# A transformer layer's schedule: loads reordered, Fourier mixing among the projections, output projection inside attention, prompt feed-forward first

## What was changed

Loads: the token blocks are loaded in quarters, block 0 at once, blocks 1 and 2 on GpSimd's queue behind the first weights, and each block is normalised, quarter by quarter, just ahead of its own projection. The four later modulation pieces move from the projections into attention, as 16 quarters. Projection runs on four banks, and the cast, the cosine product and the Fourier fold move to GpSimd. The Fourier matmuls stand between the units, the value tiles behind them, on one pair of banks. In attention, bank 7 is shared by transposes, modulation quarters and the output projection and sums of squares of blocks 2 and 0. Gate and up of the prompt block for the first three chunks run at attention's end; block 1's output projection comes after it. The diff, cut to its core:

```diff
-        order = [mb for mb in order if mb[0] < 2] + [mb for mb in order if mb[0] >= 2]
...
+        T_FOLD, T_UH, T_U, T_POS, T_PR, T_V = 8, 13, 14, (23, 25), 27, 45
+        v_order = (8, 9, 10, 11) + tuple(range(8))
...
+            for t in range(T_V + 13):
+                if t in (4, 8):
+                    sumsq1(t // 4)
+                if t < NU:
+                    project(t)
+                if is_qk(t - 1):
+                    mean_square(t - 1)
+                if is_rope(t - 3):
+                    rotate(t - 3)
+                if t == T_UH:
+                    fourier_halves()
+                if T_U <= t < T_U + 8:
+                    fourier_channels(t - T_U)
+                if t in T_POS:
+                    fourier_positions(T_POS.index(t))
+                if T_PR <= t < T_PR + 2:
+                    fourier_prompt(2 * (t - T_PR))
+                    fourier_prompt(2 * (t - T_PR) + 1)
+                if T_V <= t < T_V + 12:
+                    values(t - T_V)
...
+            def values(n):
+                i = v_order[n]
+                if n == 0:
...
+                else:
+                    h.wait_ge(v_eva, n)
+                    h.wait_ge(v_evd, n)
+                for k in range(8):
+                    h.matmul(bank(6, 256), hT[:, k, i * 128:(i + 1) * 128], win_slots[0][:, k, 256:512], start=(k == 0), stop=(k == 7))
+                for k in range(8):
+                    ins = h.matmul(bank(7), hT[:, k, i * 128:(i + 1) * 128], win_slots[1][:, k, :], start=(k == 0), stop=(k == 7))
+                ins.then_inc(v_mm, 1)
...
             for t in range(ATT_STEPS):
                 if t < NA:
                     scores(t)
                 if t < NSTEP:
                     for u in av_at[t]:
                         weighted_values(u)
+                if t in tr_step:
+                    transposes(tr_step.index(t))
+                if t in ada_step:
+                    ada_quarter(ada_step.index(t))
+                for part in range(3):
+                    if t - part in op_step:
+                        out_proj(op_step.index(t - part), part)
+                    if t - part in ss_step:
+                        sumsq2_all(ss_step.index(t - part), part)
+                if t in (NSTEP, NSTEP + 4):
+                    early_gate((t - NSTEP) // 4)
+                    early_up((t - NSTEP) // 4)
...
+            def cast_and_cos(u):
...
+                if b < 2:
+                    if w >= 2:
+                        h.wait_ge(rot_mm, w - 1)
+                    h.tensor_copy(out=qnb_r[w % 2], in_=qn_r[w % 2]).then_inc(cast_ok, 1)
...
+                    h.tensor_tensor(out=t1_r[w % 2], in0=qn_r[w % 2], in1=cosT[:, b * 512:(b + 1) * 512], op=ALU.mult).then_inc(t1_ok, 1)
...
             load_win(0)
+            for q in range(4):
+                h.dma_start(out=x[1][:, 2 * q:2 * q + 2, :], in_=xT[:, 1, 2 * q:2 * q + 2, :]).then_inc(d_x[1][q], 16)
+            h.dma_start(out=ropeT, in_=c_rope).then_inc(d_rope, 16)
+            for q in range(4):
+                h.dma_start(out=x[2][:, 2 * q:2 * q + 2, :], in_=xT[:, 2, 2 * q:2 * q + 2, :]).then_inc(d_x[2][q], 16)
             load_win(1)
             load_win(2)
...
             h.dma_start(out=cbf[:], in_=c_bf).then_inc(d_cbf, 16)
-            h.dma_start(out=lamb[:], in_=lamv.partition_broadcast(128)).then_inc(d_lamb, 16)
-            h.dma_start(out=x[0], in_=xT[:, 0]).then_inc(d_x[0], 16)
-            h.wait_ge(d_wa0[5], 16)
-            h.dma_start(out=x[1], in_=xT[:, 1]).then_inc(d_x[1], 16)
-            h.dma_start(out=x[2], in_=xT[:, 2]).then_inc(d_x[2], 16)
+            for q in range(4):
+                h.dma_start(out=x[0][:, 2 * q:2 * q + 2, :], in_=xT[:, 0, 2 * q:2 * q + 2, :]).then_inc(d_x[0][q], 16)
```

More of the change, by code:

```diff
@@ L209, in build_nc @@
[L209 to L227, removed]
@@ L282, in build_nc @@
[L282 to L299, removed]
@@ L301, in kp_no @@
-        def kp_no(u):
-            return sum(1 for x_ in range(6, u) if order[x_][1] == 2 and order[x_][0] >= 8)
-        def last_unit(g):
-            return max(u for u in range(42) if order[u][0] // 4 == g)
+        s_eps, s_cexp, s_pre = sem("s_eps"), sem("s_cexp"), sem("s_pre")
+        ada_mm, ada_ev, s_G = sem("ada_mm"), sem("ada_ev"), sem("s_G")
+        sq1_ok, ss1_mm, ln1_ok, rs1_ok = sem("sq1_ok"), sem("ss1_mm"), sem("ln1_ok"), sem("rs1_ok")
+        xn_ok, h_d, h_a = sem("xn_ok"), sem("h_d"), sem("h_a")
@@ new lines, in build_nc, with unit @@
+        si_ok, uT_ok, dn_mm, y_ok = sem("si_ok"), sem("uT_ok"), sem("dn_mm"), sem("y_ok")
+        order = [(m, b) for b in range(3) for m in range(4)] + [(m, b) for m in range(4, 14) for b in range(3)]
+        NU = len(order)
+        xf_no = [sum(1 for m, b in order[:u] if m < 2) for u in range(NU)]
+        qk_no = [sum(1 for m, b in order[:u] if m >= 2) for u in range(NU)]
+        rope_no = [sum(1 for m, b in order[:u] if m >= 2 and b < 2) for u in range(NU)]
+        def unit(t):
+            return order[t] + (t,) if 0 <= t < NU else (0, 0, -1)
@@ new lines, in is_qk, with is_rope, kst_unit, h_count @@
+        def is_qk(t):
+            return 0 <= t < NU and order[t][0] >= 2
+        def is_rope(t):
+            return is_qk(t) and order[t][1] < 2
+        def last_unit(g):
+            return max(u for u in range(NU) if order[u][0] // 4 == g)
+        def kst_unit(hh):
+            return order.index((8 + hh, 2))
+        pj_banks = (0, 1, 2, 4)
+        h_dve = [(0, 1, 2, 3, 4), (1, 3), (1, 3)]
+        h_act = [(5, 6, 7), (0, 2, 4, 5, 6, 7), (0, 2, 4, 5, 6, 7)]
+        def h_count(parts, b, k):
+            return sum(len(p) for p in parts[:b]) + sum(1 for c_ in parts[b] if c_ <= k)
@@ new lines, in build_nc @@
+        b7_next = 0
+        while n_tr < NG or n_op < 18:
+            if t >= b7_next:
+                blk = 2 if n_op < 9 else 0
+                if n_tr < NG and t >= end_step[n_tr] + TR_AFTER:
+                    tr_step[n_tr] = t
+                    b7_users.append(("tr", n_tr))
+                    n_tr += 1
+                    b7_next = t + 2
+                elif n_ada < 16 and t >= 4 + 5 * n_ada:
+                    ada_step[n_ada] = t
+                    b7_users.append(("ada", n_ada))
+                    n_ada += 1
+                    b7_next = t + 2
+                elif n_op < 18 and n_ada == 16 and n_tr > mix_of[blk] and t >= tr_step[mix_of[blk]] + 2:
+                    if n_op % 9 == 8 and t < op_step[n_op - n_op // 9 - 1] + 5:
+                        t += 1
+                        continue
+                    if n_op % 9 == 8:
+                        ss_step[n_op // 9] = t
+                        b7_users.append(("ss", n_op // 9))
+                    else:
+                        op_step[n_op - n_op // 9] = t
+                        b7_users.append(("op", n_op - n_op // 9))
+                    b7_next = t + (5 if n_op % 9 == 8 else 3)
+                    n_op += 1
+            t += 1
@@ L394, in sumsq1 @@
             def sumsq1(b):
[L395 to L398, removed]
+                if b > 0:
+                    h.wait_ge(ada_ev, 2)
+                for q in range(4):
+                    h.wait_ge(sq1_ok, 4 * b + q + 1)
+                    for k in (2 * q, 2 * q + 1):
+                        ins = h.matmul(bank(ss1_bank(b)), ones_bf, sq1[:, k, :], start=(k == 0), stop=(k == 7))
+                    ins.then_inc(ss1_mm, 1)
             h.wait_ge(d_cbf, 16)
@@ new lines, in pe_program, with project @@
+            ada_part(0, wa0[4:8], d_wa0[4:8], 7)
+            def project(u):
+                m, b = order[u]
+                g, mc = m // 4, m % 4
+                h.wait_ge(d_win[g % 3], 16 * (1 + g // 3))
+                if u == 0:
+                    h.wait_ge(ln1_ok, 1)
+                if u >= 4 and order[u - 4][0] < 2:
+                    h.wait_ge(xf_cp, xf_no[u - 4] + 1)
+                if u >= 4 and order[u - 4][0] >= 2:
+                    h.wait_ge(qn_ok, qk_no[u - 4] + 1)
+                for k in range(8):
+                    if u in (0, 4, 8):
+                        if k in h_dve[b]:
+                            h.wait_ge(h_d, h_count(h_dve, b, k))
+                        else:
+                            h.wait_ge(h_a, h_count(h_act, b, k))
+                    ins = h.matmul(bank(pj_banks[u % 4]), win_slots[g % 3][:, k, mc * 128:(mc + 1) * 128], hT[:, k, b * 512:(b + 1) * 512],
+                                   start=(k == 0), stop=(k == 7))
+                ins.then_inc(pj_mm, 1)
@@ new lines, in mean_square, with rotate @@
+            def mean_square(u):
+                v = qk_no[u]
+                h.wait_ge(sq_ok, v + 1)
+                if v > 0:
+                    h.wait_ge(ln_ok, v)
+                h.matmul(bank(3), blk64, sq_r[v % 2], start=True, stop=True).then_inc(ms_mm, 1)
+            def rotate(u):
+                w = rope_no[u]
+                h.wait_ge(cast_ok, w + 1)
+                if w > 0:
```

(197 more changed lines are left out.)

982 lines of the change are left out of this document (477 added, 505 removed).

## The computation

```python
def trunk_layer(x, cond, lp, layer_idx, rope, k_ctx, v_ctx):
    shift1, scale1, gate1, shift2, scale2, gate2 = ada_modulation(cond, w_ada, b_ada)  # silu(cond) @ w_ada + b_ada
    h = rmsnorm(x, n1) * (1 + scale1) + shift1
    proj = h @ w_in
    xf, q, k, v = jnp.split(proj, [D_FOURIER, D_FOURIER + D_QK, D_FOURIER + 2 * D_QK], axis=-1)
    q = rmsnorm(q.reshape(B, S, N_DIFF_HEADS, 2, DIFF_HEAD_DIM), qg)...   # k and v alike, v without the norm
    if rope is not None:                                                  # sample tokens only
        q = apply_axial_rope(q, *rope); k = apply_axial_rope(k, *rope)
    if k_ctx is not None:                                                 # sample tokens also see 512 cached keys
        k_all = jnp.concatenate([k, k_ctx], axis=2); v_all = jnp.concatenate([v, v_ctx], axis=2)
    o = diff_attention(q, k_all, v_all, lam)     # softmax(q1 k1) - lam * softmax(q2 k2), times v
    o = rmsnorm(o, subg) * (1.0 - lam_init)
    mix = jnp.concatenate([fourier_mix(xf), o], axis=-1) @ w_out
    x = x + gate1 * mix
    h2 = rmsnorm(x, n2) * (1 + scale2) + shift2
    x = x + gate2 * conv_glu(h2, w_gate, w_up, conv_w, conv_b, w_down)    # 3-tap conv on the gate, silu, times up
    return x, k, v
```

## The kernel as it stood

| | |
|---|---|
| time, median of 3 runs | 861.33 us (860.66 to 862.68) |
| the profiled execution: time / span of its slowest core | 862.54 us / 861.5 us |
| busy: PE / DVE / ACT / POOL | 719.2 / 408.0 / 376.5 / 45.8 us |
| mean granted TensorE clock, core 6 | 0.931 |
| first projection matmul (L442) | 84.2 us |
| first value matmul (L463) | 212.8 us |
| attention's chain begins (L759) | 264.4 us |
| first output projection matmul (L585) | 455.2 us |
| first gate matmul on the chain (L606) | 519.9 us |
| first down matmul (L644) | 744.6 us |

### One profiled run, no edit

How to read it: one execution, slowest core, us unless ns; L and a number is a source line. 1 busy time by engine, 2 the same in 40 slices (tenths; PEclk the granted TensorE clock), 3 DMA queues, 4 the chain that set the end, 5 groups by cost and what they waited for, 6 DMA issues and landing times.

```text
span 861.5 us, 12989 instructions; the slowest of 8 cores (848.7 to 861.5 us)
## 1 busy us (share of the span) xinstructions
PE 719.2 (83%) x4522; PEld 352.3 (41%) x4522; DVE 408.0 (47%) x706; ACT 376.5 (44%) x492; POOL 45.8 (5%) x88
## 2 busy tenths in 40 slices
PE   0314988787988788889968987999999999999998
PEld 0201333332545455555543433444444444444443
DVE  0224466566242676655553675555555555411111
ACT  0235576666127867889962544333333333200000
POOL 2000001100000000000002000100000000000000
PEclk9757999888989888999998999999999999999999
DMA  9998137961165000000007131333332311433111
GB/s 171 193 248 140 68 67 115 160 126 40 47 111 99 2 2 1 2 1 2 2 2 126 21 68 25 50 53 55 57 56 50 49 33 35 80 87 91 62 49 62
DMA packets 23998, 58.27 MB, mean 68 GB/s; under 512 B 5120, under 2 KB 8704, under 8 KB 22528
## 3 DMA queue, kind: packets, MB, share of 16 engines
q0 software_dynamic: 15040, 38.80, 27.9%
q1 hardware_dynamic: 8896, 18.64, 6.4%
HBM read 86.79 MB, written 9.44 MB: 112 GB/s over the span
## 4 chain that ended last, share of the span: by engine, by line
PE 61%; ACT 11%; DVE 11%; DMA 8%; issue 8%; POOL 0%; ACTq 0%; DVEq 0%; POOLq 0%; SPq 0%
PE ps_all L644 13%; PE ps_all L606 13%; PE ps_all L615 13%; DMA arena<-w_ada 6%; PE ps_all L544 6%; ACT arena L759 5%; PE ps_all L585 3%; PE ps_all L532 3%; PE ps_all L465 3%; PE ps_all L442 3%; DMA arena<-xT 2%; ACT arena L697 2%; DVE arena L914 2%; PE ps_all L463 1%; DVE arena L1014 1%
## 5 line engine op out<-in xcount | busy, mean ns | idle before, releaser
L759 ACT ACTIVATE arena<-ps_all 128x1024 bf16<-128x1024 f32 x156 | 148.0, 1033 | 27.4 <-PE ps_all L533 27.4
L606 PE MATMUL ps_all<-arena 128*128 128x512 bf16 x528 | 119.3, 382 | 6.2 <-DVE arena L1047 3.2
L615 PE MATMUL ps_all<-arena 128*128 128x512 bf16 x528 | 117.7, 379 | 0.0
L544 PE MATMUL ps_all<-arena 128*128 128x129 bf16 x1248 | 105.0, 233 | 14.8 <-DVE arena L962 14.5
L644 PE MATMUL ps_all<-arena 128*128 128x512 bf16 x528 | 114.1, 379 | 0.0
L544 PEld LDWEIGHTS ps_all<-arena 128*128 128x128 bf16 x1248 | 77.8, 103 | 50.8 <-issue 50.0
L442 PE MATMUL ps_all<-arena 128*128 128x512 bf16 x336 | 86.0, 406 | 3.9 <-ACT arena L706 3.8
L606 PEld LDWEIGHTS ps_all<-arena 128*128 128x128 bf16 x528 | 50.5, 98 | 71.7 <-issue 15.8
L644 PEld LDWEIGHTS ps_all<-arena 128*128 128x128 bf16 x528 | 51.7, 98 | 62.3 <-issue 0.2
L615 PEld LDWEIGHTS ps_all<-arena 128*128 128x128 bf16 x528 | 51.6, 98 | 62.3
L532 PE MATMUL ps_all<-arena 64*128 64x512 bf16 (+1 forms) x168 | 62.5, 384 | 13.4 <-ACT arena L759 11.1
(11 more groups left out here) (130 smaller groups left out, 737.0 us busy)
## 6 DMA issues: line engine op xcount, KB each, us to landing
arena<-w_ada POOLq DMA_DIRECT2D x24, 512.0 KB, 19.8
arena<-xT SPq DMA_DIRECT2D x3, 2048.0 KB, 20.2
yT<-arena SPq DMA_DIRECT2D x24, 256.0 KB, 2.0
arena<-w_gate POOLq DMA_DIRECT2D x22, 256.0 KB, 3.8
arena<-w_up POOLq DMA_DIRECT2D x22, 256.0 KB, 4.6
arena<-w_down POOLq DMA_DIRECT2D x8, 704.0 KB, 6.7
arena<-w_in POOLq DMA_DIRECT2D x5, 1024.0 KB, 49.3
arena<-w_out POOLq DMA_DIRECT2D x1, 2048.0 KB, 14.3
```

What stands on the lines that cost most here:

```text
L544: ins = h.matmul(o_region(r), E[:, r // 4, qb * 128:(qb + 1) * 128], v_tile(g, ti, qb), start=first and r % 3 == 0, stop=last, skip_group_ ...
L606: ins = h.matmul(bank(ffn_bank(f, b)), wg_r[f % NGU][:, k, :], hT[:, k, b * 512:(b + 1) * 512], start=(k == 0), stop=(k == 7))
L615: ins = h.matmul(bank(ffn_bank(f, 3 + b)), wu_r[f % NGU][:, k, :], hT[:, k, b * 512:(b + 1) * 512], start=(k == 0), stop=(k == 7))
L759: h.activation(out=E.rearrange("p c n -> p (c n)"), in_=ps_all[:, pr[0] * 512: pr[0] * 512 + 1024], func=AF.Exp, scale=0.125).then_inc(e_o ...
```

## Timing with the edit

The kernel now needs 1.1% less time.

The changed kernel takes 853.87 us (median; 849.09 the fastest) where the kernel before takes 861.9: ratio 0.989, interval 0.9846 to 0.9933. It is faster, by 8 us where 73 were forecast, and the time lies outside the range. The median counts one execution of 957.33 us, in which the cores of one die ran at a granted clock of 0.81; the other three have a median of 853.36 us, and the ratio leaves it out. The profile is of the fastest one, 849.09 us.

A forecast was written before the change was run, and what follows sets the result against it. Loads bound the front, then projection, values and Fourier, then attention with TensorE and ScalarE nearly full; 215 + 205 + 28 + 342 = 790 us, stated as 788, in 762 to 815.

The forecast's parts named there:

- the 84.20 us that the prediction read: Front of the kernel before: the prediction claimed that loads make the first projection wait until 84.20 us.
- First projection at 47 us, set by the loads: Front: block 0 projects once its own 2 MB, first modulation weights and one w_in slice are there, estimated at 47 us.
- Twelve units by 88 us, held by the loads of blocks 1 and 2: Early projection: the first twelve units, held by the loads of blocks 1 and 2, done by 88 us.
- Thirty units with the Fourier matmuls in 84 us: Later projection: thirty units at 2.35 us make 70 us, Fourier matmuls among them 14 us; values start near 172 us.
- Values in 43 us: Value tiles: with one pair of banks each waits for its eviction, twelve at 3.6 us instead of 2.6, making 43 us.
- Attention starting at 215 us: Attention's start, after projection, Fourier and values: 215 us instead of 264.
- Attention of 205 us to block 1's output projection: Attention, 185 us before, with modulation weights and two blocks' output projection added: 205 us, ending at 420 us.
- half of the added matmuls vanish in idle time: Attention: some 45 us of added matmuls, about half taken by idle PE and a better clock.
- Behind attention 370 us: After attention: block 1's eight chunks and norm, about 28 us, then the rest of the feed-forward part, 342 us.
- TensorE's work in the feed-forward part: Rest of the feed-forward part: PE-bound at 5.2 us for each 24 matmuls, 342 us as before.

## Looking back

### Why the prediction was wrong

The main cause of the measured outcome: waits that the change makes itself, and an attention that became longer by the work put into it, give nearly all back that it saves. It does start TensorE's projections 27.5 us earlier, at 47.6 instead of 75.1 us (the 84.20 us that the prediction read is the fourth unit), but the thirteenth unit starts at 106.1 us, where it started at 106.4. A lead of 20.6 us at attention's start, won behind that unit, is 20.6 us of delay when the last matmul with the values ends. The largest single piece is one wait at attention's fifth step. The late modulation weights, moved from the projections into attention, are asked for only behind the value tiles, and TensorE, whose program is in order, stands 13.7 us for the first quarter of them. With the quarters merely begun 16 steps later the kernel took 833.3 us instead of 853.9, ratio 0.9686 to the kernel before instead of 0.989. The second is the value tiles' single pair of banks: with two pairs it took 840.4 us. Without both waits it took 825.0 us, so these two account for 28.9 of the 66 us between forecast and measurement. Third are the output projection's matmuls in attention's second half, 18.3 us with seven of eight left out.

Point by point:

- **First projection at 47 us, set by the loads: right.** It measured 47.6 us.
- **Twelve units by 88 us, held by the loads of blocks 1 and 2: wrong, and this step named the wrong cause.** Their 96 matmuls were done at 106 us. The loads had landed at 54.3 and 64.1 us. Behind each block's four units stands the next block's norm, in one piece on ScalarE: squares of 3.9 us, the root, then six scalings. TensorE issued 8 projection matmuls in 15.2 us and 9 in 18.2. With the norms two units earlier no wait for the data appeared, and the kernel took 853.4 us: the standstill went along. With blocks 1 and 2 scaled by block 0's factors, their sums left out, the values started 7.4 us earlier and the kernel took 846.7 us. So the sums alone cost 7 us up to the values; what the scalings of the same chain cost was not isolated.
- **Thirty units with the Fourier matmuls in 84 us: 6 us too little.** They took 90, from 106 to 196 us. Late in the stage three units take 7.85 us, 2.6 each, where I put 2.35. In the kernel before, units started 3.0 us apart late in the stage (178.5, 181.5, 184.6 us), so there the stage with casts and cosine products on GpSimd is not slower by the unit.
- **Values in 43 us: 3 us too little, the mechanism right.** I had the waits for the evictions in the sum; they took 46.2 us, from 196.0 to 242.2, and 33.9 before. With two pairs of banks a tile took 2.60 us instead of 3.70 and the kernel was 13.5 us faster.
- **Attention starting at 215 us: it started at 243.3,** 28 us late by the three points above. **Attention of 205 us to block 1's output projection: it took 242.6, from 243.3 to 485.9 us.** Two steps failed here. The wait for the modulation weights was not in the sum at all; I had counted the moved quarters as matmuls only and never asked when their loads land. And I let half of the added matmuls vanish in idle time. In the first half that was right: the granted clock from 282 to 375 us rose from 0.87 to 1.00, and with the modulation quarters among them 18 or 19 steps were done in 20 us instead of 14 to 16 (300 to 360 us). In the second half it was wrong: TensorE and ScalarE were both nearly full there, and with the output projection in it 41 steps were done in 60 us instead of 63, while the exponentials waited 29.9 us for TensorE's scores. With seven of eight matmuls of each chunk left out, 24.2 us of work, the kernel took 835.6 us, 18.3 less. Work moved into this full stage was paid at three fifths to three quarters of its length.
- **Behind attention 370 us: it was 362,** as the prompt's gate and up for three chunks, counted there, had been done at attention's end. TensorE's work in the feed-forward part was as forecast, 5.18 us for 24 matmuls in both kernels.

Sum of the misses: 28 + 38 - 8 = 58 us, the profiled 848 less the 790 of the sum.

Open: how the pace of 2.6 us a unit splits between ScalarE, VectorE and GpSimd, and how much of the 37 us that still part 825 from 788 lies in the norms' scalings and how much in the output projection, in its matmuls or in the turns on the one bank that it shares. No run separates them.

### What to carry to other kernels

An early start is worth what the next stages let through: follow the lead from stage to stage, by the same piece of work in both traces, and for every load that was moved ask when it is issued, not only how long it lasts. An in-order engine that helps several stages (ScalarE here) turned a block's norm into a standstill of the others at both places in the order where it was put whole. Before moving work beside a stage, look whether any engine has room in just that stretch; here the first half of attention had it and the second half had not.

### What was unexpected of the hardware

A wait can cost more than its length, because TensorE comes out of it at a lower clock. In the standstill of 13.7 us the granted clock fell to 0.58 (250 to 264 us) and was 0.67 until 272 us, where the kernel with the quarters begun 16 steps later, without the wait, has 0.99 and 1.00. TensorE was busy in all of these 8 us; at a clock of 0.67 that is some 2.6 us of work less than at 1.00, an estimate. By 272 us both kernels have done two modulation quarters, and the one without the wait is 16 steps ahead, though its attention began 1.9 us later. At the 0.875 us a step that it takes from 250 to 264 us the two make 15.9 us, also an estimate, 2.2 more than the wait. Over the whole kernel the gain was 20.6 us by the medians and 15.9 by the spans of the profiled executions, so how much comes on top of the wait there is not settled. The matmuls show the two levels of the clock, 1.2 and 2.4 GHz. Behind the second norm of the early projection eight of 512 columns are issued 0.43 us apart, soon after 0.22 us apart (start us, us, engine, line, operation):

```profile
98.46 3.62 PE L477 MATMUL ps_all<-arena 128*128 128x512 bf16 x8
...
102.19 1.89 PE L477 MATMUL ps_all<-arena 128*128 128x512 bf16 x8
```

The Trainium skill, page "TensorE: Matmul & The Clock Gate", section "What's actually happening", names these two levels; the trace agrees.

VectorE and GpSimd slow each other down. In the kernel without the sums of blocks 1 and 2, VectorE's scaling of 128 x 1024 (two inputs in SBUF) falls on GpSimd's cast (L1325), cosine product (L1330) and Fourier fold (L1315 and L1316, two inputs of 128 x 511). The timeline of both engines (start us, us, engine, line, operation):

```profile
78.41 1.22 DVE L1045 TENSOR_TENSOR arena<-arena 128x1024 f32<-128x1024 f32 x1
80.29 2.28 DVE L1045 TENSOR_TENSOR arena<-arena 128x1024 f32<-128x1024 f32 x1
83.15 4.50 DVE L1045 TENSOR_TENSOR arena<-arena 128x1024 f32<-128x1024 f32 x2
```

```profile
78.69 1.41 POOL L1325 CAST arena<-arena 128x512 bf16<-128x512 f32 x1 [5.54 <-DVE arena L1076]
80.06 1.44 POOL L1330 TENSOR_TENSOR arena<-arena 128x512 f32<-128x512 f32 x1
...
84.32 2.25 POOL L1316 TENSOR_TENSOR arena<-arena 128x511 bf16<-128x511 f32 x1
86.53 2.25 POOL L1315 TENSOR_TENSOR arena<-arena 128x511 bf16<-128x511 f32 x1
88.74 1.26 POOL L1316 TENSOR_TENSOR arena<-arena 128x511 bf16<-128x511 f32 x1
```

Beside the fold both take some 2.25 to 2.29 us; alone VectorE takes 1.22 and GpSimd 1.26. Beside the cast VectorE keeps its 1.22 us and the cast pays, 1.41 us instead of the 0.61 that it takes alone. In the changed kernel the fold is nearly over when block 2 is scaled, and VectorE's instruction takes 1.21 to 1.53 us there. The Trainium skill, page "SBUF — State Buffer", section "Who interferes with whom", says that a VectorE instruction with two SBUF inputs contends with a GpSimd instruction that reads SBUF; the trace agrees.
